# Hybrid attention layer on eight cores: index scores as pairs of heads over 64 rows, key rotations ahead, and two low halves moved to VectorE

## The edit

The query's halves become two tiles of two heads each (`iqhi`, `iqlo`: heads 2p and 2p+1 on rows 0 to 63 and 64 to 127). For each pair and each half of the keys there are three products per head over 64 rows, 24 matmuls in all instead of 16 over 128 rows, and they and the transposes ahead of them are put earlier among the steps of K1 and K2; two query transposes do instead of four. The square sums have 32 columns instead of 128 and are put in the middle of the last step of F. GpSimd's rotations of K2 and K3 go ahead of the low halves of ZB, of which VectorE takes steps 0 and 3 between counting steps 4 and 6. ScalarE's work is reordered around this: the latent's scaling (`ckvn`) goes ahead of ZA's evacuation and all of ZB's high halves. The loads of QA's and QB's weights no longer stand behind the load of `strip`, which waits for a transposed product.

```diff
+DVE_LOWS = (2 * STEPS, 2 * STEPS + 3)
-DUTY_AT = {9: [("clo",)], 20: [("kbT", 0), ("kbT", 1)], 26: [("qa",)]}
+DUTY_AT = {4: [("low", DVE_LOWS[0])], 6: [("low", DVE_LOWS[1])], 9: [("clo",)], 21: [("kbT", 0), ("kbT", 1)],
+           26: [("qa",)]}
...
-        iqst = at("iqst", [P, IH * P], F32R, UT + 8 * K)
+        iqhi = at("iqhi", [P, IH // 2, P], F32R, UT + 8 * K)
+        iqlo = at("iqlo", [P, IH // 2, P], F32R, UT + 9 * K)
...
+        def low_done(n):
+            if n in DVE_LOWS:
+                return s_vlo, DVE_LOWS.index(n) + 1
+            return s_wlo, n + 1 - STEPS - sum(m < n for m in DVE_LOWS)
...
+        def idx_place(n):
+            p, half, e = n // 4, n // 2 % 2, n % 2
+            return 2 * p + e, half
+
+        def idx_bank(n):
+            return psum[:, 2 * (n % 2) + n // 2 % 2, :]
... SyncE
-            for n in range(STEPS, 4 * STEPS):
+            for n in range(STEPS, 6 * STEPS):
                 load_w(n)
-            sp.dma_start(uv[:, :], uv_in).then_inc(s_uv, 16)
-
             sp.wait_ge(s_tr, USE_AT[("kb", 1)] + 1)
             sp.dma_start(strip[:, :], strip_in).then_inc(s_strip, 16)
-            for n in range(4 * STEPS, 7 * STEPS):
+            sp.dma_start(uv[:, :], uv_in).then_inc(s_uv, 16)
+            for n in range(6 * STEPS, 7 * STEPS):
                 load_w(n)
... GpSimd
             rope_key(1)
-            lows(C_ZB)
             rope_key(2)
             rope_key(3)
+            lows(C_ZB, 1, 3)
+            lows(C_ZB, 4)
... ScalarE
             highs(C_ZA, 1, 4)
-            part_high(("iq",), (iqst[0:HD, :], tbank(("iq",), slice(0, HD))))
-            evac("K", 1)
-            highs(C_ZA, 4, 5)
+            part_high(("iq",), (iqhi[:, :, :].rearrange("p n q -> p (n q)"), tbank(("iq",))[:, 0:IH * HD]))
             act.wait_ge(s_gi, 64)
             act.wait_ge(s_one, 2)
             for n in range(2):
                 part_high(("ik", n), *natural(ikhi, ("ik", n), n), scales=(ikcol[:, 0:1],) * (n + 1))
-            highs(C_ZA, 5, 6)
+            evac("K", 1)
+            highs(C_ZA, 4, 5)
             for n in range(2 * IH):
                 relu_step(n)
                 if n == 3:
-                    highs(C_ZA, 6, 7)
-                elif n == 5:
-                    evac("K", 2)
+                    highs(C_ZA, 5, 6)
+            evac("K", 2)
+            highs(C_ZA, 6, 7)
...
             evac("K", 3)
-            evac("ZA", 0)
-            highs(C_ZB, 0, 4)
             act.wait_ge(s_ri, 2)
             for t in range(T):
                 v = proji[:, t, HD:HD + LAT]
                 a.activation(v, v, ACT.Copy, scale=rs_i[:, T + t:T + t + 1]).then_inc(s_ckvn, 1)
-            highs(C_ZB, 4)
+            evac("ZA", 0)
+            highs(C_ZB)
... TensorE
+            def square_sums():
+                pe.wait_ge(s_const, HALF + 5)
+                pe.wait_ge(s_acc, 2 * KT)
+                for t in range(T + 1):
+                    cols = OWN if t == T else slice(t * P, (t + 1) * P)
+                    ins = te.matmul(psum[:, B_SUMS, t * SUMW:(t + 1) * SUMW], xacc[:, cols], ones[:, 0:SUMW],
+                                    start=True, stop=True)
+                ins.then_inc(s_sums, 1)
...
+                        if k == KT - 1 and t == T // 2:
+                            square_sums()
...
-            def idx_scores(n):
-                head, half = divmod(n, 2)
-                if n >= 4:
-                    pe.wait_ge(s_isum, n - 3)
...
-                dst, q = psum[:, 2 * (head % 2) + half, :], iqst[:, head * P:(head + 1) * P]
-                cols = slice(half * 512, (half + 1) * 512)
-                te.matmul(dst, q, ikhi[:, cols], start=True, stop=False)
-                te.matmul(dst, q, iklo[:, cols], start=False, stop=True).then_inc(s_isc, 1)
+            def idx_pair(p, half):
+                if p:
+                    pe.wait_ge(s_isum, 2 * half + 2)
+                else:
+                    pe.wait_ge(s_fea, T // 2 + 1)
+                    pe.wait_ge(s_fed, T // 2)
+                    pe.wait_ge(s_fv, freed(USE_AT[("ik", 1)])[1])
+                cols = slice(half * 512, (half + 1) * 512)
+                for n, (q, k) in enumerate(((iqhi, ikhi), (iqhi, iklo), (iqlo, ikhi))):
+                    for e in range(2):
+                        ins = te.matmul(idx_bank(4 * p + 2 * half + e), q[lanes[e], p, :], k[lanes[e], cols],
+                                        start=n == 0, stop=n == 2)
+                        if n == 2:
+                            ins.then_inc(s_isc, 1)
...
-                turn(("iq",), [own_i[:, j * HD:(j + 1) * HD] for j in range(IH)])
+                turn(("iq",), [own_i[:, p * P:(p + 1) * P] for p in range(IH // 2)])
...
-            unit("K", 1, {6: idx_query})
-            unit("K", 2, {1: idx_keys, 5: lambda: [idx_scores(n) for n in range(4)]})
-            unit("K", 3, {1: lambda: [idx_scores(n) for n in range(4, 6)],
-                          3: lambda: [idx_scores(n) for n in range(6, 2 * IH)]})
+            unit("K", 1, {3: idx_query, 5: idx_keys})
+            unit("K", 2, {1: lambda: [idx_pair(0, half) for half in range(2)], 4: lambda: idx_pair(1, 0),
+                          6: lambda: idx_pair(1, 1)})
+            unit("K", 3)
... VectorE
+                elif name[0] == "low":
+                    c, k, raw, _, _ = stream(name[1])
+                    dve.wait_ge(s_whi, name[1] + 1)
+                    v.tensor_tensor(split_of(c, 1)[:, k, :], raw, split_of(c, 0)[:, k, :].bitcast(F32), ALU.subtract)\
+                        .then_inc(s_vlo, 1)
```

More of the change, by code:

```diff
@@ L282, in hybrid_layer @@
         B_OWN_I = 4
-        B_SUMS = 5
+        B_SUMS, SUMW = 5, 32
         B_VA = 7
@@ L302, in hybrid_layer @@
         s_whi, s_wlo, s_klo = sem("w_rounded"), sem("w_split"), sem("k_split")
+        s_vlo = sem("w_split_by_dve")
         s_proj, s_sums = sem("projected"), sem("squares_summed")
@@ L377, in load_w @@
                 elif n >= NRAW + STEPS:
-                    sp.wait_ge(s_wlo, n - NRAW - STEPS + 1)
+                    sp.wait_ge(*low_done(n - NRAW))
                 src = wkeys if c == C_K else wrest[c - C_ZA]
@@ L646, in relu_step @@
                 act.wait_ge(s_isc, n + 1)
-                src = psum[:, 2 * (n // 2 % 2) + n % 2, :]
+                src = idx_bank(n)
                 a.activation(src, src, ACT.Relu).then_inc(s_rel, 1)
@@ L909, in _ @@
             ins.then_inc(s_proj, 1)
[L911 to L917, removed]
             def unit(kind, t, between=None):
@@ L933, in unit @@
                         else:
-                            pe.wait_ge(s_wlo, (STREAM.index(c) - 1) * STEPS + k + 1)
+                            pe.wait_ge(*low_done(STREAM.index(c) * STEPS + k))
                     if between and k in between:
@@ L938, in unit @@
                 ins.then_inc(s_proj, 1)
-            def idx_scores(n):
-                head, half = divmod(n, 2)
-                if n >= 4:
-                    pe.wait_ge(s_isum, n - 3)
-                if n < 4:
+            lanes = (slice(0, HD), slice(HD, P))
+            def idx_pair(p, half):
+                if p:
+                    pe.wait_ge(s_isum, 2 * half + 2)
+                else:
                     pe.wait_ge(s_fea, T // 2 + 1)
                     pe.wait_ge(s_fed, T // 2)
-                if n == 0:
                     pe.wait_ge(s_fv, freed(USE_AT[("ik", 1)])[1])
-                dst, q = psum[:, 2 * (head % 2) + half, :], iqst[:, head * P:(head + 1) * P]
                 cols = slice(half * 512, (half + 1) * 512)
-                te.matmul(dst, q, ikhi[:, cols], start=True, stop=False)
-                te.matmul(dst, q, iklo[:, cols], start=False, stop=True).then_inc(s_isc, 1)
+                for n, (q, k) in enumerate(((iqhi, ikhi), (iqhi, iklo), (iqlo, ikhi))):
[4 more added lines that the diff above has]
+                            ins.then_inc(s_isc, 1)
             def key_turn(p):
@@ L1116, in out_part @@
                 for k in ks:
-                    pe.wait_ge(s_wlo, (STREAM.index(n) - 1) * STEPS + k + 1)
+                    pe.wait_ge(*low_done(STREAM.index(n) * STEPS + k))
                     ins = three(bank, yhi[:, k, :], ylo[:, k, :], split_of(n, 0)[:, k, :], split_of(n, 1)[:, k, :],
@@ L1302, in _ @@
             dve.wait_ge(s_sums, 1)
[L1303 to L1306, removed]
+            sums = psum[:, B_SUMS, 0:(T + 1) * SUMW].rearrange("p (t c) -> p t c", c=SUMW)[:, :, 0:1]
+            v.tensor_scalar(ms[:, :].unsqueeze(2), sums, 1.0 / D, EPS, ALU.mult, ALU.add).then_inc(s_ms, 2)
             for k in range(KT // 2, KT):
@@ L1309, in _ @@
             dve.wait_ge(s_rs, 1)
+            dve.wait_ge(s_proj, 1)
             dve.wait_ge(s_sin, 4)
@@ L1351, in _ @@
                             rs_i[:, 0:T].unsqueeze(2).unsqueeze(3).to_broadcast(both), ALU.mult).then_inc(s_ikr, 1)
-            part_low(("iq",), (iqst[HD:P, :], tbank(("iq",), slice(0, HD)), iqst[0:HD, :]))
```

(8 more changed lines are left out.)

## The program it belongs to

```python
u = rmsnorm(h, norm_in_gain)                       # h: 1024 tokens x 1024
proj = u @ w_in                                    # one combined projection
qa, ka, va, za, qb, ckv, zb, iq, ik, iw = split_columns(proj)
# branch A: 8 heads, dilated windows, keys ka, values va, gate za
o_a = dilated_mixture(rope(qa), rope(ka), va)
y_a = rmsnorm(o_a * silu(za), branch_norm_gain_a)
# branch B: the indexer picks 256 keys per query
iq = rope(iq.reshape(B, S, 4, 64))
ik = rope(rmsnorm(ik, idx_k_norm_gain))            # one key of 64 per token
I  = sum_h iw[h] * relu(iq[h] @ ik.T)              # 4 heads, causal
sel = top_k(I, 256)
ckv = rmsnorm(ckv, kv_norm_gain); kb = rope(ckv @ w_uk)
o_b = attention(rope(qb), kb[sel], ckv[sel]) @ w_uv
y_b = rmsnorm(o_b * silu(zb), branch_norm_gain_b)
out = rmsnorm(h + concat(y_a, y_b) @ w_out, final_norm_gain)
```

## Where the time went without the edit

| what | value |
|---|---|
| time, median of 3 runs | 207.89 us (207.54 to 207.94) |
| profiled execution: time, span of its slowest core | 207.18 us, 205.4 us |
| spans of the 8 cores | 204.3 to 205.4 us |
| busy of the span: PE, DVE, ACT, POOL | 188.5 (92%), 154.3 (75%), 126.6 (62%), 126.9 (62%) us |
| granted TensorE clock of the cores | 0.988 to 0.994 |
| POOL `wlo` L432, 128x512 | 56 of them, 1292 ns each |
| DVE counting L1373, 128x1024 | 31 of them, 1278 ns each |
| first matmul of the nine square sums (L914) to first of unit K0 | 37.54 to 39.48 us |
| four query transposes (L856, `own_i`), busy | 0.60 us |
| PE waiting in all: for ACT `fhi` at the start, for POOL `wlo`, for ACT `proji` (L679) | 7.7, 1.4, 0.3 us |
| weight loads (PEld) of L861 waiting for POOL `wlo` | 4.6 us, 8 times |

### One profiled run, no edit

How to read it: one execution, slowest core, us unless ns; L and a number is a source line. 1 busy time by engine, 2 the same in 40 slices (tenths; PEclk the granted TensorE clock), 3 DMA queues, 4 the chain that set the end, 5 groups by cost and what they waited for, 6 DMA issues and landing times.

```text
span 205.4 us, 3363 instructions; the slowest of 8 cores (204.3 to 205.4 us)
## 1 busy us (share of the span) xinstructions
PE 188.5 (92%) x1150; PEld 159.7 (78%) x1150; DVE 154.3 (75%) x335; ACT 126.6 (62%) x264; POOL 126.9 (62%) x150
## 2 busy tenths in 40 slices
PE   0499999999999999998999999999999999999970
PEld 0399999999888877975877888877777778888750
DVE  3469999595559999999989999975658687645342
ACT  2669999274758396923645523498867869363321
POOL 2224342147926699999999990995399695590011
PEclk9999999999999999999999999999999999999996
DMA  5998997740651047369474373000057337000002
GB/s 91 226 308 303 221 280 242 215 140 1 191 168 52 0 116 217 81 169 290 155 205 126 93 200 118 2 0 0 3 137 209 121 102 139 14 0 3 0 0 102
DMA packets 13680, 25.91 MB, mean 126 GB/s; under 512 B 2272, under 2 KB 3424, under 8 KB 13664
## 3 DMA queue, kind: packets, MB, share of 16 engines
q1 hardware_dynamic: 13664, 25.70, 45.3%
HBM read 25.17 MB, written 0.52 MB: 125 GB/s over the span
## 4 chain that ended last, share of the span: by engine, by line
PE 43%; POOL 5%; issue 2%; ACT 0%; POOLq 0%; DVE 0%
PE psum L856 9%; PE psum L861 9%; PE psum L863 8%; PE psum L862 8%; PE psum L1028 6%; POOL wlo L432 5%; PE psum L1052 3%; PE psum L1108 1%; PE psum L1133 1%; ACT hg L830 0%; POOLq L156 0%; POOL rs_y L453 0%; POOL kb L465 0%; DVE ms_y L1507 0%
## 5 line engine op out<-in xcount | busy, mean ns | idle before, releaser
L432 POOL TENSOR_TENSOR wlo<-wraw,whi 128x512 fp32r<-128x512 f32 x56 | 70.9, 1292 | 10.2 <-ACT whi L565 7.1
L861 PE MATMUL psum<-whi,uhi 128*128 128x512 f32 (+1 forms) x128 | 51.1, 399 | 1.5 <-POOL wlo L432 1.4
L862 PE MATMUL psum<-wlo,uhi 128*128 128x512 f32 (+1 forms) x128 | 49.1, 383 | 0.0
L863 PE MATMUL psum<-whi,ulo 128*128 128x512 f32 (+1 forms) x128 | 49.0, 383 | 0.0
L1373 DVE TENSOR_SCALAR_CACHE_REDUCE hits<-score,cand 128x1024 uint8<-128x1024 f32 x31 | 39.6, 1278 | 1.0
L565 ACT ACTIVATE whi<-wraw 128x512 fp32r<-128x512 f32 (+1 forms) x46 | 26.3, 620 | 10.7 <-DMA wraw<-wrest 10.7
L861 PEld LDWEIGHTS psum<-whi,uhi 128*128 128x128 f32 x128 | 24.2, 189 | 8.2 <-POOL wlo L432 4.6
L863 PEld LDWEIGHTS psum<-whi,ulo 128*128 128x128 f32 x128 | 24.2, 189 | 4.1
L862 PEld LDWEIGHTS psum<-wlo,uhi 128*128 128x128 f32 x128 | 24.3, 190 | 3.3
L488 POOL TENSOR_TENSOR flo<-fraw,fhi 128x516 fp32r<-128x516 f32 x8 | 10.5, 1316 | 20.1 <-ACT fhi L602 20.1
L1215 DVE TENSOR_TENSOR plo<-psum,phi 128x512 fp32r<-128x512 f32 x16 | 10.7, 687 | 6.1 <-ACT phi L575 3.8
(11 more groups left out here) (232 smaller groups left out, 437.1 us busy)
## 6 DMA issues: line engine op xcount, KB each, us to landing
wraw<-wrest SPq DMA_DIRECT2D x56, 256.0 KB, 3.8
xraw<-xt SPq DMA_DIRECT2D x7, 512.0 KB, 8.4
fraw<-wfirst SPq DMA_DIRECT2D x8, 258.0 KB, 5.7
wraw<-wkeys SPq DMA_DIRECT2D x6, 224.0 KB, 7.6
xraw<-xt SPq DMA_DIRECT2D x2, 256.0 KB, 4.6
caus<-caus SPq DMA_DIRECT2D x1, 512.0 KB, 6.3
h<-xrows SPq DMA_DIRECT2D x1, 512.0 KB, 5.5
fgain<-fgain SPq DMA_DIRECT2D x1, 512.0 KB, 6.7
```

The source lines that it names most:

```text
L432: g.tensor_tensor(split_of(c, 1)[:, k, 0:CHUNK_W[c]], raw, hi, ALU.subtract).then_inc(s_wlo, 1)
L861: te.matmul(dst, xh, wh, start=first, stop=False, **kw)
L862: te.matmul(dst, xh, wl, start=False, stop=False, **kw)
L863: return te.matmul(dst, xl, wh, start=False, stop=last, **kw)
```

## On the chip

The kernel needs nearly the same time, 0.46% less.

| | before | after |
|---|---|---|
| time, median of 20 runs each | 207.64 us (207.17 to 208.77) | 206.45 us (205.70 to 208.75, and one of 223.01) |
| ratio of after to before, 95% interval | | 0.9954 (0.9934 to 0.9975) |
| profiled execution: time, span of its slowest core | 207.18 us, 205.4 us | 205.96 us, 204.2 us |

The kernel became faster, by 1.2 us where 3.1 were forecast (207.89 to 204.8 us). In the run of 223.01 us two cores had a granted clock of 0.86 where the others had 0.99; such slow runs are left out of every ratio here.

A forecast was written before the change was run, and what follows sets the result against it. TensorE was taken to bound the kernel almost throughout. Savings of 0.5, 0.2, 0.2, 1.7 and 0.8 us made 3.4 us; less 0.3 us for new waits, 207.89 us became 204.8 us, range 203.5 to 206.7 us.

The forecast's parts named there:

- the work: TensorE work that disappears: 0.5 us from index products, 0.2 us from two transposes fewer, 0.2 us from square sums.
- the smaller waits: TensorE's smaller waits in ZB and QA and the one for the scaled latent: worth another 0.8 us.
- TensorE is busy for 92%, so work that disappears from it counts: Whole kernel: TensorE bounds it almost throughout; only its vanished work and its waits ahead of 110 us count.
- the index products: Index scores on TensorE: 16 matmuls cost about 3.7 us, 24 over 64 rows about 3.2 us, saving 0.5 us.
- two transposes: Query transposes of the index part on TensorE: two fewer save 0.2 us.
- the square sums: Square sums on TensorE: they keep their 18 passes and should give almost nothing, 0.2 us.
- The price, 1.58 us for a block of twelve attention scores: Index scores priced like attention scores over 64 rows: twelve of 512 columns take 1.58 us, so 24 about 3.2 us.
- GpSimd is ready when ZB ends, so V0's wait goes, 1.7 us: At V0: rotations moved ahead and two low halves on VectorE free GpSimd by ZB's end, removing 1.7 us lost.
- VectorE limits it, through its first mask: VectorE's search: count starts some 4 us earlier, first mask nearly 3 us earlier than 135.44, about 1 us to spare.

## Review

### Why the prediction was wrong

The direction was right and so was the place; the size was not, 3.1 us forecast and 1.2 us measured. The main cause of what was gained is that GpSimd is free for V's low halves earlier: they began at 82.76 us instead of 85.54 us on core 0, and the stretch of V0 and V1 fell from 13.10 to 12.02 us in the mean of the cores. With both of GpSimd's parts undone, its rotations behind ZB's low halves and all eight of these its own, the time from K0 to the last matmul was 158.72 us, against 157.37 us in the changed kernel and 158.75 us before. By these distances nothing else of the change reached the end of the kernel by itself. The main cause of what is missing is that this wait went only by half, because VectorE's subtraction `clo` holds up V's first low halves (1.0 us), and that the work and the smaller waits, 1.7 us of the sum, gave 0.7 us.

**"TensorE is busy for 92%, so work that disappears from it counts" failed.** The prediction gave the index products 0.5 us, two transposes 0.2 us and the square sums 0.2 us. The stretch with the index products and their transposes became only 0.15 us shorter (24.70 to 24.55 us). With the old form of the scores put back at the new places it was 24.45 us: the 24 matmuls over 64 rows cost 0.35 us more than the 16 over 128 rows, where 0.5 us less were forecast. The price, 1.58 us for a block of twelve attention scores, was right for a block of twelve, which took 1.59 us here. But two blocks had six, and six took 0.90 us and not half of 1.58; and each of the three blocks also holds up the products at its ends, by 0.2 us. So the 24 cost 4.0 us instead of 3.2 us, and the 16 of the old form 3.65 us. The two transposes saved gave 0.23 us, as forecast. The square sums gave nothing: their 18 passes took 1.94 us with 128 columns and again 1.94 us with 32, 0.108 us a pass either way; the prediction had said almost nothing and yet counted 0.2 us.

More important, what TensorE saved wasn't worth anything ahead of a wait that hangs on another engine. With GpSimd's parts undone TensorE reached ZB 0.70 us earlier than before and V0's end at the same time as before. A busy share tells that an engine is short of time, not that its time ends last in that stretch.

**"GpSimd is ready when ZB ends, so V0's wait goes, 1.7 us" was right in its first half, and the wait went only by half.** V0's stretch became 1.08 us shorter in the mean. On two of the eight cores raw weights of ZB landed late, so that V came later too; on the six others V0's stretch became 0.84 us shorter, and about 1.0 us of wait stayed. GpSimd was indeed ready, and idled 2.69 us. But VectorE's subtraction `clo` (two inputs of 128x1024) met V's first low halves: they block each other, one of them took 2.29 us instead of 1.29 us, and the eight took 11.05 us instead of 10.04 us. With `clo` one counting step earlier, where GpSimd is idle, V0 and V1 took 11.27 us, the wait was gone, and on the cores with no other disturbance the kernel ended 1.0 us earlier. Without the clash the term would thus have been of the size forecast, 13.10 less 11.27 us. The prediction looked at how much work GpSimd has and not at when VectorE's two-input instructions fall on it. Before the change the same `clo` fell on a rotation, one part of which took 1.19 us where its like took 0.32 us; so the clash existed already, in a place where it wasn't looked for.

**"The smaller waits in ZB and QA and for the scaled latent are worth 0.8 us" held for the latent alone.** The wait for the scaled latent gave 0.55 us. ZB gained nothing: its last step no longer waits for GpSimd, but step 3 waits for a low half that VectorE makes only between two counting steps, at 77.7 us, 0.6 us too late, on all eight cores. On six cores the stretch went from 6.27 to 6.35 us by this exchange. On the two others ZB's last raw weights landed late and the stretch was 7.56 and 8.10 us; that makes nearly all of the 0.45 us that ZB lost in the mean. The low half that VectorE makes for ZB's step 0 also frees the slot for the load of step 6, which is issued 1.5 us before ZB's first matmul instead of 3.3 us; that this is why weights come late is likely and not shown. In QA TensorE's idle time before the last step stayed, 0.23 us after 0.27 us. With VectorE's two low halves one counting step earlier ZB's stretch was 6.01 us on all eight cores, and the whole 156.99 us against 157.24 us on the six cores.

**"VectorE limits it, through its first mask" named the right engine and the wrong consequence.** The mask came only 0.7 us earlier on core 0 (134.75 against 135.44 us) where nearly 3 were forecast, and this cost nothing: from kb's transposes to the last matmul the distance was 96.24 us against 96.32 us. The count began 3.0 us earlier there, where 4 were forecast. What cost time is what VectorE does for ZB and V in the first third of its search. A good part of its lateness there comes from `flip`, an instruction on 30 columns that took 0.25 us before on seven cores and 1.35 us in the changed kernel on all eight: it now falls on GpSimd's low halves of ZA. In the kernel with the old form of the scores it missed them on seven cores, which ended 156.13 to 156.31 us after K0; on the eighth the instruction behind `flip`, on one column, hit them instead and took 1.29 us, and that core ended after 157.09 us. So some 0.9 us seem to hang on one such small instruction; that rests on this comparison of cores and not on a kernel made for it.

**The two parts of GpSimd's relief fill the same gap.** The prediction named both, 3.5 us of rotations and two low halves, as what makes GpSimd ready. Undoing only the low halves on VectorE cost 0.10 us from K0 to the last matmul and undoing only the order of the rotations 0.35 us, undoing both 1.35 us. Before ZB has ended V's high halves can't be written, and with the rotations ahead GpSimd idled 2.35 us even without VectorE's help. With the rotations behind, the median time was 207.83 us, 1.4 us above the changed kernel, in ten runs whose ratio to before (0.9933 to 1.0002) overlaps with the changed kernel's. In the profiled one, on two of eight cores, late weights of ZB pushed the rotations into V, and these ended 0.9 and 1.0 us later than the changed kernel's undisturbed cores. So the rotations ahead are the part that carries the gain, and the low halves on VectorE also brought the clash with `clo`: with them undone alone, V0's stretch was 11.30 us.

### What to carry to other kernels

When work is moved from GpSimd to VectorE, or in time, lay the two engines' timelines over each other and look for VectorE instructions with two SBUF inputs on top of GpSimd instructions: such a pair doesn't overlap, and a small instruction can wait a whole large one out. Put them where the other idles; here one counting step made 1.0 us. Compare cores of one kind: means over cores with and without a late load showed 0.45 us lost in ZB where the undisturbed cores lost 0.08. Then, before saved work is counted, ask which engine ends last in the stretch behind it: 0.7 us gained by TensorE ahead of GpSimd's eight low halves were worth nothing, and two reliefs that fill the same gap are worth little more than one.

### What was not expected of the hardware

- A VectorE instruction with two SBUF inputs and a GpSimd one that reads SBUF exclude each other: `flip` on 30 columns went from 0.25 to 1.35 us, part of a rotation from 0.32 to 1.19 us, a low half from 1.29 to 2.29 us, while the counting instruction on 128x1024 stayed at 1.28 us.
- Products over 64 rows as pairs keep their price of 0.23 us a pair only in long runs: a block of them between 128-row products cost some 0.4 us on top.
- A float32 product's pass with a new weight load took 0.108 us in the mean of 18, with 128 columns and with 32.
